# One broadcast row of minus u for each lane, head and direction of the mLSTM, read with several biases

**Trace summary.** The page is one execution under the profiler, slowest core; times in us unless marked ns, Lnnn a source line. Parts: engine busy times, 40 slices in busy tenths (PEclk is TensorE's granted clock), DMA queues, the critical chain, the costliest instruction groups (busy, mean ns, idle before and its releaser), DMA issues.

```text
span 1243.8 us, 19794 instructions; the slowest of 8 cores (1232.8 to 1243.9 us)
## 1 busy us (share of the span) xinstructions
PE 1102.3 (89%) x6902; PEld 602.5 (48%) x6902; DVE 461.7 (37%) x994; ACT 387.4 (31%) x838; POOL 85.6 (7%) x161
## 2 busy tenths in 40 slices
PE   1389999999999989888999877888877999989998
PEld 0134434444434436555666534555533458646665
DVE  0341112321112375533545355566543235312211
ACT  2311110011111233334444447666564123311100
POOL 2000100000100001000001121111011000100000
PEclk9589999999999999999999889999977999999999
DMA  9982993036794202323143172200055805994211
GB/s 192 218 138 34 143 171 67 1 50 114 126 170 77 56 17 39 64 52 77 35 104 77 42 121 52 52 18 27 10 94 98 157 1 82 172 181 85 42 38 64
DMA packets 30450, 104.44 MB, mean 84 GB/s; under 512 B 7892, under 2 KB 17236, under 8 KB 21780
## 3 DMA queue, kind: packets, MB, share of 16 engines
q0 software_dynamic: 15920, 81.60, 39.0%
q1 hardware_dynamic: 14436, 21.59, 5.3%
HBM read 173.22 MB, written 11.55 MB: 149 GB/s over the span
## 4 chain that ended last, share of the span: by engine, by line
PE 71%; DMA 12%; ACT 7%; issue 5%; DVE 4%; POOL 1%; ACTq 0%; DVEq 0%; SPq 0%; POOLq 0%
PE ps L840 13%; PE ps L918 9%; PE ps L1036 8%; PE ps L957 7%; PE ps L1340 6%; DMA wring<-f1w 6%; PE ps L977 5%; PE ps L1025 4%; DMA arena<-xT 4%; PE ps L1020 4%; PE ps L1276 3%; DMA wring<-f2w 2%; ACT arena L1629 2%; PE ps L1354 2%; PE pst L863 1%
## 5 line engine op out<-in xcount | busy, mean ns | idle before, releaser
L840 PE MATMUL ps<-hh,wring 128*128 128x512 bf16 x1056 | 234.9, 383 | 14.4 <-DVE hh L1706 9.7
L1739 DVE TENSOR_TENSOR arena<-arena,ps 128x512 bf16<-128x512 f32 (+1 forms) x110 | 69.7, 634 | 301.8 <-PE ps L840 213.4
L840 PEld LDWEIGHTS ps<-hh,wring 128*128 128x128 bf16 x1056 | 102.6, 99 | 144.0 <-issue 26.1
L1427 ACT ACTIVATE arena<-ps 128x512 f32<-128x512 f32 (+1 forms) x110 | 60.9, 554 | 322.8 <-PE ps L840 229.9
L1036 PE MATMUL ps<-hh,wring 128*128 128x512 bf16 (+1 forms) x704 | 138.4, 346 | 4.6 <-ACT arena L1457 2.2
L957 PE MATMUL ps<-hh,wring 128*128 128x512 bf16 (+1 forms) x704 | 116.6, 328 | 5.6 <-DMA wring<-f2w 4.7
L918 PE MATMUL ps<-arena 128*128 128x512 bf16 x528 | 114.8, 379 | 0.0
L1036 PEld LDWEIGHTS ps<-hh,wring 128*128 128x128 bf16 x704 | 65.6, 99 | 62.7 <-issue 15.9
L957 PEld LDWEIGHTS ps<-hh,wring 128*128 128x128 bf16 x704 | 68.9, 98 | 52.7 <-issue 8.5
L918 PEld LDWEIGHTS ps<-arena 128*128 128x128 bf16 x528 | 51.4, 98 | 62.1 <-issue 0.4
L1025 PE MATMUL ps<-wring,hh 128*128 128x256 bf16 x576 | 74.0, 286 | 0.1
(11 more groups left out here) (237 smaller groups left out, 1288.2 us busy)
## 6 DMA issues: line engine op xcount, KB each, us to landing
arena<-w_ada POOLq DMA_DIRECT2D x18, 1024.0 KB, 16.4
wring<-w_ml POOLq DMA_DIRECT2D x14, 1024.0 KB, 8.6
wring<-f1w POOLq DMA_DIRECT2D x8, 1024.0 KB, 40.3
wring<-f2w POOLq DMA_DIRECT2D x8, 1024.0 KB, 14.4
arena<-w_mg POOLq DMA_DIRECT2D x6, 1024.0 KB, 24.7
arena<-f1w POOLq DMA_DIRECT2D x8, 704.0 KB, 20.9
arena<-f2w POOLq DMA_DIRECT2D x4, 1408.0 KB, 27.5
nC<-stage SPq DMA_DIRECT2D x16, 256.0 KB, 2.2
```

The costliest lines, as they stand in the source:

```text
L840: inst = E.matmul(ps[:, 0:n], wv[:, kc, j * 128:(j + 1) * 128], T.hh[:, g, kc, 0:n], start=(kc == 0), stop=(kc == KC - 1))
L1427: A.activation(out=T.sil[idx % 2][:, 0:n], in_=T.ps[2 * (idx % 3)][:, 0:n], func=AF.Silu).then_inc(S.sil, 1)
L1739: V.tensor_tensor(dst, T.sil[idx % 2][:, 0:n], T.ps[2 * (idx % 3) + 1][:, 0:n], ALU.mult).then_inc(S.mul, 1)
```

**Timings so far.**

| what | value |
|---|---|
| time, median of 3 runs | 1348.37 us (1254.36 to 1349.44) |
| profiled execution, its time | 1245.15 us |
| its span on the core shown | 1243.8 us (all cores: 1232.8 to 1243.9) |
| TensorE matmul busy | 1102.3 us (89%) |
| VectorE busy | 461.7 us (37%) |
| ScalarE busy | 387.4 us (31%) |
| chain that ended last, TensorE's share | 71% |

**Computes.**

```python
def step(carry, xs):                       # one chunk of one head and direction
    b = jnp.cumsum(fc, axis=-1)
    log_d = jnp.where(tril, b[..., :, None] - b[..., None, :] + ic[..., None, :], -jnp.inf)
    a = b + m[..., None]
    m_t = jnp.maximum(a, jnp.max(log_d, axis=-1))
    dmat = jnp.exp(log_d - m_t[..., None])          # decay block
    inter = jnp.exp(a - m_t)                        # weight of the state before the chunk
    s = jnp.einsum('bhtd,bhsd->bhts', qc, kc) * dmat
    num = s @ v + inter[..., None] * (qc @ C)
    ...
```

**Modification.** A token D now broadcasts the 256 columns once. ScalarE reads these 256 columns for the first exponential, and 128 of the same columns again for the second. The token IB no longer has a bank or matmuls; for the latent lane ScalarE reads the same 256 columns in token D a third time, first of all, with the bias of the initial state. IB stays in the order as a token of VectorE, which now waits for the end of token D of the latent lane. The number and the sizes of ScalarE's instructions stay as they were.

```diff
-XTOK = [t for t in ORDER if t[0] in ("D", "IB", "KT", "PF", "ST", "TR", "MS", "PM", "KC", "TA")]
+XTOK = [t for t in ORDER if t[0] in ("D", "KT", "PF", "ST", "TR", "MS", "PM", "KC", "TA")]
...
-            pe_rows_out(k, ps[:, 0:256], r, 0, 256)
-            pe_rows_out(k, ps[:, 256:384], r, (1 - d) * 128, 128).then_inc(S.x, 1)
-        elif kind == "IB":
-            h, d = t[1:]
-            ps = x_bank(k, t).bitcast(F32)
-            E.wait_ge(S.g_nu, 2)
-            pe_rows_out(k, ps[:, 0:256], row(2, h, d), 0, 256).then_inc(S.x, 1)
+            pe_rows_out(k, ps[:, 0:256], r, 0, 256).then_inc(S.x, 1)
...
+            if u == 2:
+
+                if h:
+                    A.wait_ge(S.qi, 2 * (h - 1) + d + 1)
+                A.activation(out=T.ibc[d][:], in_=ps[:, 0:256], func=AF.Exp, bias=T.colo[:, 6, r:r + 1])
+
             A.activation(out=T.Dm[h % 2][:, 2 * u + d, 0:256], in_=ps[:, 0:256], func=AF.Exp, bias=T.colo[:, d, r:r + 1])
-            A.activation(out=T.Dm[h % 2][:, 2 * u + d, 256:384], in_=ps[:, 256:384], func=AF.Exp, bias=T.colo[:, 1 - d, r:r + 1]).then_inc(S.xa, 1)
-        elif kind == "IB":
-            h, d = t[1:]
-            ps = T.pst[XTOK.index(t) % 2][:].bitcast(F32)
-            r = row(2, h, d)
-            A.wait_ge(S.x, XTOK.index(t) + 1)
-            if h:
-                A.wait_ge(S.qi, 2 * (h - 1) + d + 1)
-            A.activation(out=T.ibc[d][:], in_=ps[:, 0:256], func=AF.Exp, bias=T.colo[:, 6, r:r + 1]).then_inc(S.xa, 1)
+            A.activation(out=T.Dm[h % 2][:, 2 * u + d, 256:384], in_=ps[:, (1 - d) * 128:(2 - d) * 128], func=AF.Exp,
+                         bias=T.colo[:, 1 - d, r:r + 1]).then_inc(S.xa, 1)
...
         elif kind == "IB":
             h, d = t[1:]
-            e, n = X_AT[t]
-            V.wait_ge(S.xa, n)
+            V.wait_ge(S.xa, X_AT[("D", 2, h, d)][1])
```

More of the change, by code:

```diff
@@ L492, in x_engine @@
 def x_engine(t):
-    return "A" if t[0] in ("D", "IB", "ST", "MS", "KC") else "V"
+    return "A" if t[0] in ("D", "ST", "MS", "KC") else "V"
 FILL_AT = counted(FILLS, fill_engine)
```

**Predicted.** TensorE was taken as the limit, or nearly, where the change acts; three quarters of 11.1 us of removed matmul steps, some 8 us, off 1245.15 us or slightly above gave about 1239 us, range 1229 to 1257.

**Effect.** Faster: a run takes 0.95% less time than it did.

The changed kernel took 1237.32 us, median of 7 runs; in the same sessions the kernel before took 1254.36 us. The ratio of the two is 0.9905, with a 95% interval from 0.9884 to 0.9927: about 12 us of 1250. Some executions of either kernel come out several per cent longer (the 1348.37 us shown ahead is one), and the ratio leaves them out; without them the medians are 1250.3 us before and 1237.2 us after. The two profiled executions took 1245.15 and 1237.32 us.

A forecast was written before the change was run, and what follows sets the result against it.

The forecast's parts named there:

- the expectation that the change stays within 2%: Whole kernel: chance 0.91 of staying within 2%, 0.06 of faster by over 2%, 0.03 of slower by over 2%.
- The sum of the steps: TensorE, start-to-start steps of the removed matmuls: 24 x 0.32 = 7.7 us plus 8 x 0.43 = 3.4 us, together 11.1 us.
- the share of this that lies on the path: Of the 11.1 us taken from TensorE, three quarters, some 8 us, were taken to shorten the span.
- The first and the last head: In heads 0 and 3, some of TensorE's freed time was expected only to lengthen a wait; no separate size given.
- the initial state's exponential could move ahead of the decay block without harm: ScalarE, latent lane: the moved 485 ns exponential delays the decay block by as much, but no new wait of weight expected.
- The way to a slower kernel: No freed time on the path, 8 moved exponentials each delaying the decay block by 485 ns: 3.9 us slower, 1249 us.

**Why the prediction was right, and where it was too low.**

The main cause of the outcome is the one that was forecast: TensorE bounds the mLSTM stretch, and the change takes 64 matmuls from it. With these 64 matmuls put back into columns that nobody reads, and all else left as changed, the kernel took 1.0002 times the time before (0.9988 to 1.0015), against 0.9905 (0.9884 to 0.9927) for the change itself.

- The direction was right, and so was the expectation that the change stays within 2%: the gain is 0.95% (0.73 to 1.16). That the forecast of 1239 us lies so close to the 1237.32 us measured is partly luck, for two misses cancel. It set out from one execution of the kernel before, 1245.15 us or slightly above, where the executions compared took about 1250 us; and it took off some 8 us where about 12 came off.
- The sum of the steps was right. The matmuls were priced by the distance from one start to the next, 0.16 us for 128 columns and 0.21 to 0.22 us for 256, which gave 7.7 us for the decay blocks' second broadcast, 3.4 us for the initial state's, and 11.1 us together. With the first part alone taken out the kernel took 0.9945 of the time before, about 6.9 us of 1250; with the second alone 0.9974, about 3.3 us; with both about 11.9 us, and the interval, 9 to 14.5 us, holds the sum.
- The term that was mis-sized is the share of this that lies on the path, taken as three quarters, some 8 us. In the two middle heads (of four), at the full granted clock in both kernels, 4.9 of the removed 5.6 us (two heads of 2.78 us) came off the stretch, nearly nine tenths. The first and the last head were expected to give less, and gave as much: 2.5 us in the first at a granted clock of 0.96 in both kernels, and 2.8 us in the last, where a core of the kernel before at the full clock took 38.4 us and one after it 35.6. Freed time lengthened waits little: TensorE's idle time grew from about 1.6 to about 1.75 us in a middle head. The profiled core shows a larger fall in the last head, since it took 41.3 us before at a granted clock of 0.92; the change isn't shown to have a part in that clock.
- That the initial state's exponential could move ahead of the decay block without harm was right. With the matmuls back and the exponential moved, the two middle heads took 88.8 us, just as before the change, though VectorE's wait for that exponential had become shorter (3.8 us against 11.6). The way to a slower kernel, 8 delays of 485 ns on the path, did not occur.
- The forecast didn't say why the removed matmuls were dear, and a price by columns would have missed: 48 matmuls at 0.056 us and 16 at 0.109 us, the steps between matmuls over 128 rows, come to an estimated 4.4 us, where the steps in the pairs come to 11.1. Each pair is one matmul over 128 rows and one over 64. Where the number of rows changes, the next matmul started about 0.1 us late (steps of 0.16 us at 128 columns against 0.056); with the same 64 matmuls put back over 128 rows throughout, a step of 128 columns was 0.06 to 0.07 us and the kernel took 0.9948 of the time before (0.9928 to 0.9967), where putting them back with the 64 rows cost all of the gain. That the weight is one column broadcast 128 times is not the reason: with plain weights put back in the same row pattern the ratio was 1.0019. So somewhat less than half of the gain is columns streamed (1.8 of the 4.9 us in the two middle heads), and the rest the changes of row count that went with them.

With the second matmul of the pair over 128 rows too, its load of 0.10 us was listed 0.05 us ahead of it (592.82 and 592.87 us) behind a step of 0.07 us; over 64 rows, with plain weights, the load stood at its own matmul behind a step of 0.16 us. Why TensorE didn't start the load ahead there was not isolated; the runs show where the delay stands, its size of about one load, and that equal row counts remove it.

**What to carry to other kernels.**

Price a removed matmul by the step from its start to the next one's in the trace, not by its columns and not by its duration; and where TensorE is busy for 96% of a stretch, as in the middle heads here, expect nearly all of that to reach the span. Set the forecast out from several executions of the kernel before, not from the profiled one. Look for broadcasts and other small matmuls that are made again only to be read with another bias: the reading engine can read one bank several times at little cost (here ScalarE's second read of 128 columns took 374 ns, against 362 ns from columns of its own). Where matmuls over fewer rows alternate with full ones, count the changes of row count as well, about 0.1 us each here.

**What was not expected of the hardware.**

A matmul over 64 rows behind one over 128, and one over 128 behind one over 64, both started 0.1 us later than the columns ahead of them ask for: steps of 0.16 us at 128 columns and 0.21 us at 256, against 0.06 to 0.07 us at 128 columns and 0.109 us at 256 where both have 128 rows. The weight load, listed with the matmul ahead and 0.11 us before its own in a stream of equal rows, was listed only with its own matmul there (both at 622.92 us). A weight column broadcast 128 times was no dearer than a plain tile: steps of 0.16 and 0.21 us with either. Also, the same head took 38.4 or 41.3 us on two cores of one execution of the kernel before, with the same 5.3 us of idle TensorE and a granted clock of 1.00 against 0.92 (0.50 in 6.8 us of it), which is as much as the change takes out of a head: heads were comparable only at equal clock.
